# Attention probabilities scaled on VectorE instead of ScalarE, and gate products issued on both sides of the value products

**Profiler page.** One profiled execution on the slowest core, in us unless ns is written; L12 is line 12 of the kernel. 1 busy time (PEld: TensorE's weight loads), 2 busy tenths in 40 slices (PEclk: granted clock), 3 DMA queues, 4 the chain that ended last, 5 costly groups with the idle time before them and its releaser, 6 DMA issues.

```text
span 1832.2 us, 23273 instructions
## 1 busy us (share of the span) xinstructions
PE 1782.9 (97%) x8458; PEld 1439.1 (79%) x8458; DVE 714.3 (39%) x1127; ACT 663.3 (36%) x1060; POOL 787.3 (43%) x355
## 2 busy tenths in 40 slices
PE   7999999999999999999999999999999999999997
PEld 5888888876877777777878888888766788888886
DVE  4222230078767876236452222200775522222002
ACT  4222331163232477785342223211423432323212
POOL 5444444444453522324554444444522444444442
PEclk9999999999999999999999999999999999999998
DMA  4232323322333221112222322223241222223231
GB/s 157 94 101 92 103 92 99 125 84 79 119 120 110 89 70 47 47 47 81 92 92 92 103 92 95 100 92 103 91 134 47 91 93 96 98 92 103 92 101 71
DMA packets 51070, 170.58 MB, mean 93 GB/s; under 512 B 6584, under 2 KB 7096, under 8 KB 50880
## 3 DMA queue, kind: packets, MB, share of 16 engines
q1 hardware_dynamic: 46368, 161.86, 26.8%
q10 hardware_dynamic: 4640, 7.89, 1.5%
HBM read 161.84 MB, written 2.11 MB: 89 GB/s over the span
## 4 chain that ended last, share of the span: by engine, by line
PE 84%; DVE 7%; issue 3%; ACT 2%; DMA 2%; POOL 1%; ACTq 0%; SPq 0%; DVEq 0%; POOLq 0%
PE bank L468 23%; PE bank L470 23%; PE bank L469 23%; PE bank L659 8%; DVE input_low L1263 2%; PE bank L704 2%; PE bank L730 2%; PE bank L822 1%; DVE head_root L1402 1%; PE bank L721 1%; DMA tile<-tile 1%; DMA raw_weights<-weights 1%; POOL weights_low L405 1%; DVE tile L1394 1%; PE bank L602 1%
## 5 line engine op out<-in xcount | busy, mean ns | idle before, releaser
L405 POOL TENSOR_TENSOR weights_low<-raw_weights,weights_high 128x1024 fp32r<-128x1024 f32 x296 | 715.0, 2418 | 1010.7 <-ACT weights_high L922 1010.5
L468 PE MATMUL bank<-input_high,weights_high 128*128 128x512 f32 x1424 | 564.9, 397 | 21.5 <-DVE input_low L1263 14.7
L470 PE MATMUL bank<-input_low,weights_high 128*128 128x512 f32 x1424 | 557.0, 391 | 0.0
L469 PE MATMUL bank<-input_high,weights_low 128*128 128x512 f32 x1424 | 556.7, 391 | 0.0
L922 ACT CAST weights_high<-raw_weights 128x1024 fp32r<-128x1024 f32 x296 | 308.0, 1043 | 341.9 <-DMA raw_weights<-weights 289.6
L468 PEld LDWEIGHTS bank<-input_high,weights_high 128*128 128x128 f32 x1424 | 268.9, 189 | 88.5 <-issue 18.5
L469 PEld LDWEIGHTS bank<-input_high,weights_low 128*128 128x128 f32 x1424 | 269.1, 189 | 57.3 <-issue 2.2
L470 PEld LDWEIGHTS bank<-input_low,weights_high 128*128 128x128 f32 x1424 | 268.9, 189 | 56.5
L468 PE MATMUL bank<-hidden_high,weights_high 128*128 (+1 forms) x528 | 205.4, 389 | 0.0
L469 PE MATMUL bank<-hidden_high,weights_low 128*128 (+1 forms) x528 | 205.4, 389 | 0.0
L470 PE MATMUL bank<-hidden_low,weights_high 128*128 (+1 forms) x528 | 205.4, 389 | 0.0
(11 more groups left out here) (228 smaller groups left out, 1807.8 us busy)
## 6 DMA issues: line engine op xcount, KB each, us to landing
raw_weights<-weights SPq DMA_DIRECT2D x296, 512.0 KB, 3.4
tile<-tile ACTq DMA_DIRECT2D x36, 64.0 KB, 2.5
residual<-x_t SPq DMA_DIRECT2D x4, 512.0 KB, 8.2
out_t<-out_t SPq DMA_DIRECT2D x8, 256.0 KB, 2.2
glu_stacked<-glu_padded ACTq DMA_DIRECT2D x24, 64.0 KB, 3.6
glu_stacked<-glu_padded SPq DMA_DIRECT2D x24, 64.0 KB, 3.6
mem_in<-mem_t ACTq DMA_DIRECT2D x1, 1024.0 KB, 4.8
tile<-forget_sums ACTq DMA_DIRECT2D x4, 256.0 KB, 3.3
```

The costliest lines, as they stand in the source:

```text
L405: pool.tensor_tensor(wl[:, u % RING, :], raw[:, u % RING, :], wh[:, u % RING, :].bitcast(F32), ALU.subtract).then_inc(low_done, 1)
L468: pe.matmul(out, wh[:, u % RING, w], rh, start=start, stop=False)
L469: pe.matmul(out, wl[:, u % RING, w], rh, start=False, stop=False)
L470: return pe.matmul(out, wh[:, u % RING, w], rl, start=False, stop=stop)
```

**Old kernel.**

- time, median of 3 runs: 1834.05 us (1833.95 to 1836.17)
- profiled execution: 1834.05 us, its span 1832.2 us
- TensorE busy: 1782.9 us, 97% of the span
- VectorE, ScalarE, GpSimd busy: 714.3, 663.3, 787.3 us
- 640 to 826 us: TensorE, VectorE, ScalarE, GpSimd busy: 181.63, 93.78, 141.30, 57.79 us
- 640 to 700 us alone: VectorE, ScalarE busy: 47.75, 43.78 us
- granted TensorE clock from 640 to 826 us: 1.00

**Reference program.**

```
def fox_attention(q, k, v, logf):
    ...
        s = s + ci.transpose(0, 2, 1)[..., None] - c_keys[:, :, None, :]
        s = jnp.where(key_pos[None, :] <= qpos[:, None], s, -jnp.inf)
        p = jax.nn.softmax(s, axis=-1)
        return jnp.einsum('bhqk,bkhd->bqhd', p.astype(v.dtype), v)
...
def dsa_attention(q, k, v, iq, ik, iw, k_sel):
    ...
        _, idx = lax.top_k(score, k_sel)
        ...
        p = jax.nn.softmax(s, axis=-1)
        return jnp.einsum('bqhk,bqkd->bqhd', p.astype(vs.dtype), vs)
...
        o_c = memory_attention(mq, km, vm)
        branches = jnp.stack([o_a, o_b, o_c], axis=2)
        proj = jnp.einsum('bsnw,nwd->bsnd', branches, w_branch[l])
        gates = jax.nn.sigmoid(g.reshape(B, S, N_BRANCHES, D))
```

**Patch.** The multiply of the probabilities by the inverse row sum moves from ScalarE to VectorE, right behind the reciprocal that makes its scalar; the semaphore between the two goes. In TensorE's loop one half of a pair's gate products is issued ahead of the value products and the other half behind them, where before all came behind.

```
             for p in range(PAIRS + WEIGH_LAG):
                 if p < PAIRS:
                     scores(p)
+                k = FILLS[FLUSH + p]
+                fill(k - k // 2)
                 if p - WEIGH_LAG >= IDX_PAIRS:
                     weigh(p - WEIGH_LAG)
-                fill(FILLS[FLUSH + p])
+                fill(k // 2)
                 if IDX_PAIRS <= p - TURN_LAG < PAIRS:
                     turn(p - TURN_LAG)
...
-                for n in (2 * p, 2 * p + 1):
-                    if N_IDX <= n < len(ITEMS):
-                        ext, c = ITEMS[n][3], n % 4
-
-                        act.wait_ge(sem("sum_inverse"), n - N_IDX + 1)
-                        act.activation(soft[c][:, 0:ext], soft[c][:, 0:ext], ACT.Copy, scale=stat[:, 2, c:c + 1]
-                                       ).then_inc(sem("probs"), 1)
...
             def normalise(n):
                 ext, s, c = ITEMS[n][3], n - N_IDX, n % 4
                 dve.wait_ge(sem("exped"), s + 1)
-                if s >= 4:
-
-                    dve.wait_ge(sem("probs"), s - 3)
-                dve.reciprocal(stat[:, 2, c:c + 1], stat[:, 1, c:c + 1]).then_inc(sem("sum_inverse"), 1)
+                own(dve.reciprocal(stat[:, 2, c:c + 1], stat[:, 1, c:c + 1]))
+                dve.tensor_scalar(soft[n % 4][:, 0:ext], soft[n % 4][:, 0:ext], stat[:, 2, c:c + 1], None,
+                                  ALU.mult).then_inc(sem("probs"), 1)
```

**Estimate beforehand.** TensorE was taken to set the pace in the attention stage, with losses in small gaps. The terms -1.4 (order), -0.9 (tail) and +1.3 us (VectorE multiplies) summed to -1.0 us: 1833 us, from 1828.5 to 1837.5.

**Effect.** Run time went up by 0.58%.

The changed kernel takes 1842.95 us (median of 5 runs, 1842.36 to 1845.44), against 1834.05 us for the kernel before. All 26 executions of the changed kernel on record (1841.02 to 1846.17 us) have a median of 1844.63 us; the ratio over the runs on record is 1.0058, 95% interval 1.0047 to 1.0068. The changed kernel is slower by some 9 to 11 us, above the forecast range, where a small gain was forecast.

What follows compares the result with a forecast made beforehand.

Steps and rivals of the forecast that it cites:

- the order of the gate products: TensorE's attention loop: half the gate products ahead of the value products yield 3.4 us, less perhaps 2 us: 1.4 us won.
- the tail: Last pair, ScalarE ahead of the last copy: its two scaling instructions took 0.92 us; about 0.9 us of wait goes.
- the multiplies on VectorE: 80 softmax multiplies come to VectorE, using up its room beside the 512-key search: 1.3 us put on the path.
- The stall on VectorE: A 128x512 multiply took 0.43 us alone, 2.52 us while GpSimd was subtracting; 1.3 us on the path.
- A stall now and then: Beside the 512-key search, two multiplies of 0.15 to 0.43 us with occasional stalls use up some 1.0 us of room.
- the gap before the value products: Shared-key heads on TensorE: 4.9 us in all, 2.7 waiting for ScalarE's copy and 2.2 issue; all counted as yield.
- The 1.2 us forecast for the memory pairs: Memory heads: 4.2 us of gap before value products, 2.96 of it the very last pair; 1.2 us counted as yield.
- The extra entry into the second half of the gate products: One more 0.17 us issue gap in each of the 16 shared-key pairs: about 2.7 us lost.
- The strongest way to slower: Stalls in many of 16 pairs beside the search make VectorE pacer: 16 x 0.4 = 6 us, near 1840; slower 0.17.

**Why the prediction was wrong.**

**The main cause.** The multiplies that came to VectorE are stalled behind GpSimd's work just where VectorE is nearly full, and so VectorE sets the pace in some of the 16 fox pairs: they took 74.9 us before and 83.9 us after. That the stalls are needed was shown: with GpSimd's work cut to 8 columns, and VectorE's and TensorE's instructions unchanged in number and size, the time was 1834.12 us, level with before (1834.81 us in the same session), and the fox pairs took 75.7 us. That the full VectorE is needed too was shown for stalled multiplies of up to 1.44 us: with the search of the keys taken out of most fox pairs, and the multiplies there still stalled by 7.9 us in all, the time was 1835.96 us and the fox pairs again took 75.7 us. In the changed kernel itself some 11 us of such stalls in the dsa pairs, where VectorE has room, made only the first of these pairs longer, by 1.0 us. Whether the stalls of the changed kernel's fox pairs, of multiplies of up to 2.58 us, would cost nothing on a VectorE with room was not tried.

**The sum.** The forecast had -1.4 us for the order of the gate products, -0.9 us at the tail and +1.3 us for the multiplies on VectorE. The stretches between scores in the profiles give +2.4 us for the order (the kernel with the gate products split and the multiply left on ScalarE, against the kernel before), -0.8 us for the tail and +9.1 us for the multiplies (the fox and dsa pairs of the changed kernel against those of the kernel with the split alone), together some 10.6 us.

**The stall on VectorE: right mechanism, mis-sized.** This is the step that failed by most. The prediction saw that an instruction of this kind lasts 2.5 us while GpSimd subtracts, and that VectorE has only about 1 us to spare for a pair in the search of 512 keys, and put 1.3 us on the path for it. With the multiply moved to VectorE and the order of the gate products left as before, the fox pairs grew by 6.6 us (up to 1.7 of it, by estimate, for 3.4 us at half the clock) and the dsa pairs by 1.6 us, against 0.8 us won at the tail; the time was 1842.43 us, a ratio of 1.0050 (1.0032 to 1.0069). The 30 multiplies in the trace of the changed kernel's fox pairs took 23.9 us; at the means of the run with GpSimd's work cut (286, 354, 420 and 487 ns for 128, 256, 384 and 512 columns, where the prediction reckoned with 0.15 to 0.43 us) they take 11.4 us. So some 12.5 us of stall came to VectorE, which had been busy for 62.5 of 80 us: the undisturbed multiplies still fit, the stalls do not. "A stall now and then" was never multiplied out: GpSimd was busy for 23.3 of the 80 us, 10 of the 30 multiplies were lengthened by it, and a pair's second multiply can meet GpSimd's next instruction (2.40 us, then 1.23 us, in the pair at 653 us). Four of the 16 fox pairs, in each of which both multiplies were stalled in this way, are longer by 1.6 to 2.8 us than with the split alone, 7.9 of the 8.1 us in all.

A rule of the Trainium skill bears on it: the page "SBUF — State Buffer", section "Who interferes with whom", says that tensor_scalar on VectorE can enter a mode which takes a pair of ports shared with GpSimd, and that whichever of the two engines issues second is blocked for the whole instruction of the first. The trace agrees: a multiply of 128x384 issued 0.2 us into a GpSimd subtraction of 2.38 us lasted 2.40 us, and 0.42 us without GpSimd's work.

**The order of the gate products: forecast to win 1.4 us, it lost some 2 us.** With the gate products split and the multiply left on ScalarE, the kernel took 1836.95 us against 1834.81 us, a ratio of 1.0015 (1.0005 to 1.0024); its fox pairs are longer by 0.8 us and its dsa pairs by 1.7 us. The step that failed is that the gap before the value products would go with the wait in it. The wait for ScalarE did go from the fox and dsa pairs, but a group of value products that follows a gate product starts after an issue gap of 0.36 us, in all 32 of them, 11.6 us in all; before, these gaps summed to 6.6 us (1.7 fox, 4.9 dsa), since the fox value products came behind the mask product almost without one. (Matmuls overlap these gaps of the weight loads, so they are not lost time one for one.) The 1.2 us forecast for the memory pairs came to 0.1 us. The extra entry into the second half of the gate products was counted, at 2.7 us for dsa, and about right: the issue gaps before gate products grew from 2.7 to 5.0 us there.

**The tail: right.** The two scaling instructions that left ScalarE ahead of the last copy had taken 0.92 us, and 0.9 us was forecast; from the last scores to the last value products it took 9.05 us before and 8.25 us in each run with the multiply on VectorE.

**The strongest way to slower** was named rightly, stalls that make VectorE the pacer beside the search, at 6 us and about 1840 us. It came larger, with the split's loss on top, and not as 0.4 us in each of 16 pairs but as some 2 us in four of them.

**Left open.** The move of the multiply alone (1842.43 us, 4 runs) and the whole change (1842.95 us, 5 runs) look level, although the split alone costs about 2 us. All 26 executions of the whole change on record have a median of 1844.63 us, 2.2 us above the move alone, which fits; but the intervals of the two ratios (1.0032 to 1.0069 and 1.0047 to 1.0068) overlap, so it is not shown. The stalls differ as well: 8.0 us in the fox pairs with the move alone, 12.5 us with the whole change, so which multiplies meet GpSimd depends on the order around them. With GpSimd's work cut, the fox and dsa pairs are 2.5 us longer than before and 0.8 us is won at the tail, and yet the time is level; in its profile the stretch behind the attention is 3.6 us shorter than before. What made it so is not known.

**What to carry to other kernels.**

Before an instruction moves to an engine, read that engine's room in the stretch where it lands, not over the stage (VectorE 62.5 of 80 us busy beside the search, but 19 of 70 us behind it), and price the instruction with its stalls: here 12.5 us on 30 multiplies, as much again as their undisturbed 11.4 us, and in bursts of two. Moving work off an engine that sets no pace (ScalarE) wins only what the tail shows, here 0.8 us. A reorder that removes a wait wins at most what of the gap was wait, so look at what the instruction costs behind its new neighbour.

**What the runs showed of the hardware that had not been expected.**

The first value product (a 128x64 weight load) behind a gate product (128x128) has an issue gap of 0.36 us, behind the fox mask product (128x128 as well) almost none (1.7 us over 16 pairs, 0.7 of it a wait), and between scores and value products, in 8 of the 16 dsa pairs of the kernel before, 0.28 us (2.2 us in 8 gaps). What sets the difference was not tried.

VectorE could be busy for 73.47 of 80 us without a pause in TensorE's matmuls (busy for 80.00 of 80 us, with GpSimd's work cut), where in the changed kernel 76.71 of 80 us, with multiplies of up to 2.6 us, went with fox pairs 8.1 us longer. That it is the last few per cent, and that they come in long pieces, is a reading of these two numbers; the length of single stalls was not tried apart from their sum.
